# Products of gathered value rows taken four at a time in the second layer's attention stretch

### What is the reference?

```python
def peer(x, w_query, sub_keys, expert_u, expert_v):
    ...
    sc = jnp.einsum('thpc,hpnc->thpn', q, sub_keys).astype(jnp.float32)
    top_s, top_i = lax.top_k(sc, PEER_TOPK)
    ...
    expert = i1 * PEER_KEYS + i2
    gate = jax.nn.softmax(cand_s, axis=-1)
    def chunk(args):
        xc, ec, gc = args
        h = jnp.einsum('cd,chkd->chk', xc, expert_u[ec])
        coef = (gc * jax.nn.gelu(h.astype(jnp.float32))).astype(xc.dtype)
        return jnp.einsum('chk,chkd->cd', coef, expert_v[ec])
    ...

def reference(x, ...):
    h = x
    for i in range(DEPTH):
        j = i // 2
        if i % 2 == 0:
            h = h + stick_breaking_attention(rmsnorm(h, sb_norm[j]), sb_w_qkv[j], sb_w_o[j])
        else:
            h = h + sliding_window_attention(rmsnorm(h, sw_norm[j]), sw_w_qkv[j], sw_q_gain[j],
                                             sw_k_gain[j], sw_sinks[j], sw_w_o[j])
        h = h + peer(rmsnorm(h, ffn_norm[i]), peer_w_query[i], peer_sub_keys[i], peer_u[i], peer_v[i])
    return h
```

### Which lines change?

In slots 19 to 43 the v products of the unit before go by fours. The bounds of every call of `v_rows` are rounded down to multiples of four, so a group of four gathers is taken at the first place at which all four were asked for before: places 2, 4, 5 and so on of the old order that don't complete a four hold no product any more. In a four, all four arrivals are waited for, and the loop goes over the two halves outside and over the four gathers inside. The place of each gather is released with its second half. Elsewhere nothing changes.

```diff
--- before.py
+++ after.py
@@ -1089,6 +1089,24 @@
                                         stop=(k >= TOPK - GROUPS), skip_group_check=True)
                     ins.then_inc(v_slots_free, 1)
 
+            def unit_by_fours(n, k0, k1):
+
+                if k0 == 0:
+                    pe.wait_ge(acc_added, n)
+                for first in range(k0, k1, GROUPS):
+                    ks = range(first, first + GROUPS)
+                    for k in ks:
+                        pe.wait_ge(v_landed[k % SLOTS], 16 * (2 * n + k // SLOTS + 1))
+                    pe.wait_ge(weight_ready, n * TOPK + first + GROUPS)
+                    for c in range(HALVES):
+                        for k in ks:
+                            g = k % GROUPS
+                            ins = pe.matmul(acc[c][g * GROUP_ROWS:(g + 1) * GROUP_ROWS, :], weight[:, octet_of(k), :],
+                                            v_ring[:, k % SLOTS, c * BANK:(c + 1) * BANK], start=(k < GROUPS),
+                                            stop=(k >= TOPK - GROUPS), skip_group_check=True)
+                            if c + 1 == HALVES:
+                                ins.then_inc(v_slots_free, 1)
+
             pe.sem_inc(v_slots_free, SLOTS)
             pe.sem_inc(proj_done, PROJ)
             for c in (q_done, kv_done, pq_done, wo_done):
@@ -1168,7 +1186,10 @@
                 m = n - 1
 
                 def v_rows(k0, k1):
-                    if m >= 0:
+
+                    if NORM_SLOTS[2] <= n <= TURN_SLOTS[3]:
+                        unit_by_fours(m, GROUPS * (k0 // GROUPS), GROUPS * (k1 // GROUPS))
+                    elif m >= 0:
                         unit(m, k0, k1)
```

### What did one profiled run look like?

One profiled execution on the slowest core, in us unless ns is written; L12 is line 12 of the kernel. 1 busy time (PEld: TensorE's weight loads), 2 busy tenths in 40 slices (PEclk: granted clock), 3 DMA queues, 4 the chain that ended last, 5 costly groups with the idle time before them and its releaser, 6 DMA issues.

```text
span 3115.1 us, 31035 instructions
## 1 busy us (share of the span) xinstructions
PE 2459.0 (79%) x9168; PEld 1050.8 (34%) x9168; DVE 2326.9 (75%) x5659; ACT 632.5 (20%) x2156; POOL 1964.8 (63%) x2114
## 2 busy tenths in 40 slices
PE   8937888897777788788777878888777777778777
PEld 6634354453122233233322323433322222222211
DVE  2348877788777778888877878878877777777774
ACT  2312221323011122212311222222211011110111
POOL 1126766567777766576676666665677766677775
PEclk9968999999999999899999989999899999999999
DMA  9889999999999999999999999999999999999999
GB/s 290 276 295 391 406 409 392 390 392 396 410 409 410 409 403 345 393 404 393 384 409 410 402 360 365 401 402 352 357 409 409 410 410 410 410 409 408 407 397 346
DMA packets 378421, 1205.44 MB, mean 387 GB/s; under 512 B 37008, under 2 KB 96912, under 8 KB 374928
## 3 DMA queue, kind: packets, MB, share of 16 engines
q0 software_dynamic: 294912, 1073.87, 87.6%
q1 hardware_dynamic: 83344, 129.59, 12.2%
HBM read 1186.54 MB, written 35.65 MB: 392 GB/s over the span
## 4 chain that ended last, share of the span: by engine, by line
DMA 27%; PE 26%; DVE 25%; POOL 11%; issue 9%; SPq 1%; ACT 1%; DVEq 0%; ACTq 0%; POOLq 0%
DMA u_ring<-in_peer_u,expert 18%; PE acc L1087 11%; DVE u_ring L1471 9%; DMA v_ring<-in_peer_v,row_expert 7%; POOL v_ring L552 6%; POOL u_ring L552 5%; PE qk_bank L877 4%; PE vo_bank L884 1%; DVE h L1324 1%; DVE h L1479 1%; PE vo_bank L1018 1%; PE z_bank L930 1%; SPq L376 1%; PE vo_bank L957 1%; DVE x_cur L1467 1%
## 5 line engine op out<-in xcount | busy, mean ns | idle before, releaser
L1087 PE MATMUL acc<-v_ring,weight 128*32 128x512 f32 x4096 | 1539.2, 638 | 363.1 <-DMA v_ring<-in_peer_v,row_expert 307.0
L1471 DVE CUSTOM_DVE_ANT_0 u_ring<-u_ring,x_cur 128x1024 f32<-128x1024 f32 x1024 | 1226.1, 1218 | 398.6 <-DMA u_ring<-in_peer_u,expert 383.8
L552 POOL DMA_INDIRECT v_ring<-in_peer_v,row_expert x1024 | 972.9, 950 | 618.4 <-PE acc L1087 347.5
L552 POOL DMA_INDIRECT u_ring<-in_peer_u,expert x1024 | 974.6, 952 | 381.5 <-issue 265.4
L1087 PEld LDWEIGHTS acc<-v_ring,weight 128*32 128x32 f32 x4096 | 332.9, 114 | 1354.5 <-DMA v_ring<-in_peer_v,row_expert 697.9
L877 PE MATMUL qk_bank<-xT,peer_w 128*128 128x256 f32 x992 | 229.0, 385 | 0.0
L739 ACT ACTIVATE weight<-row_mask,row_coef 128x32 f32<-128x32 f32 x1024 | 224.1, 307 | 2.2
L877 PEld LDWEIGHTS qk_bank<-xT,peer_w 128*128 128x128 f32 x992 | 185.4, 192 | 48.4 <-issue 25.1
L722 ACT ACTIVATE gelu_exp<-g 128x16 f32<-128x16 f32 x64 | 13.6, 213 | 922.1 <-DVE g L1488 922.1
L1479 DVE TENSOR_TENSOR h<-acc,h 128x512 f32<-128x512 f32 x128 | 82.0, 682 | 38.4 <-PE acc L1087 38.4
L548 POOL TENSOR_SCALAR_AFFINE_SELECT work<-work 128x128 f32<-128x128 f32 x32 | 13.6, 438 | 137.1 <-ACT work L634 136.8
(11 more groups left out here) (214 smaller groups left out, 2463.6 us busy)
## 6 DMA issues: line engine op xcount, KB each, us to landing
peer_w<-peer_laid SPq DMA_DIRECT2D x26, 1152.0 KB, 8.4
peer_laid<-in_peer_w_query SPq DMA_DIRECT2D x16, 1024.0 KB, 7.8
u_ring<-in_peer_u,expert POOLq DMA_INDIRECT x1024, 13.6
v_ring<-in_peer_v,row_expert POOLq DMA_INDIRECT x1024, 13.6
wo<-in_sb_w_o SPq DMA_DIRECT2D x16, 512.0 KB, 5.6
w_queries<-in_sw_w_qkv SPq DMA_DIRECT2D x4, 2048.0 KB, 32.4
wo<-in_sw_w_o SPq DMA_DIRECT2D x32, 256.0 KB
w_queries<-in_sb_w_qkv SPq DMA_DIRECT2D x8, 512.0 KB, 5.0
```

What stands on the lines that cost most here:

```text
L552: pool.indirect_dma_start(ring[:, slot, :], None, table.rearrange("l e d -> (l e) d"), bass.IndirectOffsetOnAxis(ap=rows, axis=0), element ...
L1087: ins = pe.matmul(acc[c][g * GROUP_ROWS:(g + 1) * GROUP_ROWS, :], weight[:, octet_of(k), :], v_ring[:, k % SLOTS, c * BANK:(c + 1) * BANK] ...
L1471: dve.tensor_tensor_reduce(row, row, x_cur[:], 1.0, 0.0, ALU.mult, ALU.add, hid[:, n % 2, k:k + 1]).then_inc(u_slots_free, 1)
```

### How fast was the old version?

| | |
|---|---|
| measured time, median of 3 | 3119.79 us (3114.43 to 3121.3) |
| the profiled execution's own time | 3116.83 us |
| its span | 3115.1 us |
| TensorE, matmul | 2459.0 us, 79% of the span |
| VectorE | 2326.9 us, 75% |
| GpSimd | 1964.8 us, 63% |
| ScalarE | 632.5 us, 20% |
| bytes moved by DMA | 1205.44 MB, mean 387 GB/s |
| v products (L1087), matmul | 1539.2 us, 4096 records |
| v gathers on GpSimd (L552) | 972.9 us, 1024 issues, idle before them 618.4 us |

### What was expected?

The prediction took gathers on the DMA engines to bound the kernel nearly everywhere, with an attention chain holding it in two places. A gain of 19 - 6 = 13 us, plus some 2 us from milder dips, gave 3105 us, range 3090 to 3124.

### What happened to the run time?

Change in run time: -0.41%.

The changed kernel takes 3108.14 us (median of 5 runs, 3103.16 to 3108.81), the kernel before 3119.79 us; the ratio is 0.9959, with a 95% interval of 0.9946 to 0.9971. By the two medians that is 11.7 us less, by the ratio, which is made from all the runs, 12.8 us. The time is inside the forecast range and 3 us above its centre.

What follows compares the result with a forecast made beforehand.

Steps and rivals of the forecast that it cites:

- the gain is capped by the DMA engines: Second layer's attention: gathers bound the kernel nearly everywhere, so only what starves the DMA engines can shorten it.
- a chain shorter by 6 us in each of 16 attention slots: TensorE-VectorE chain: stops of about 6.8 us go, less some 0.6 us of ScalarE copy; 96 us of TensorE time.
- 19 us and 2 more from milder dips: Four low DMA windows lack 0.09 to 0.16 of 40 us, together 19 us; milder dips give some 2 us.
- two places short of work: Second layer's attention: DMA share falls to 0.87 to 0.94 in only two places, against 1.03 elsewhere.
- a third of it is lost to the later release of ring places: Attention slots: v ring slots come free later, so a third of the gain is taken back, 19 - 6 = 13 us.
- 1.94 us for a four: v products on TensorE: four gathers ready together take 1.94 us, about the time of one, writing four different column groups.
- an early release delayed by some 5 us: Attention slots: first two v ring slots are held some 5 us longer, until four landed and the q projection is done.
- The TensorE time saved: 16 attention slots: 6 us off the chain in each, 96 us of TensorE time.

### Why was the prediction right, and where a step of it failed?

**The main cause, shown.** The gain comes from where TensorE's v products stand (a slot is the work on one of 64 units of the mixer; the change touches slots 19 to 43, in 16 of which attention runs as well). The old order put single gathers of 1.9 to 3.6 us between the steps of the attention, on a chain that crosses VectorE and TensorE; rounding the places to fours takes most of them out. From 1240 to 2260 us VectorE's waits for the attention's products fell from 102.3 to 50.8 us. With the new places alone and the old loop, one gather at a time, the kernel took 3101.84 us, a ratio of 0.9939 to the kernel before, against 0.9959 for the whole change. That the new loop sends four gathers through TensorE together is not the cause: this run gave back 169 of the 235 us of TensorE time that the fours save (897 us busy in the stretch, 728 with the fours, 964 before) and was faster. The other 66 us stay saved by the places themselves, as products that stand together overlap in the old loop too, and no run shows fewer stops without this overlap. With only gathers 8 to 15 moved to fours, most of whose stops lie between the attention steps, it took 3102.67 us; with only gathers 0 to 7 moved, 3126.87 us, slower than before, and VectorE's waits stayed at 103.1 us.

**That the gain is capped by the DMA engines: right.** The prediction saw a chain shorter by 6 us in each of 16 attention slots, but credited only the time in which the DMA engines lacked work, 19 us and 2 more from milder dips. The slots show both. The two that shrank most, 20 and 34, became 4.8 and 5.2 us shorter. The first three slots of two of the attention's runs became 10.7 and 11.1 us shorter, and the two slots after them 8.0 and 7.9 us longer, at a DMA share (the busy share of the 16 DMA engines) of 1.04 in the fourth attention slot. The packets' own time, added up over the 16 DMA engines and divided by 16 (the shares of the DMA queues, 100.6% of 1209.2 us and 101.5% of 1197.4 us), is 1216 us in slots 19 to 44 before and 1215 us after. Where the engines are never short, in slots 45 to 62, the same sum is 785.3 us in 767.0 us of time, a factor of 1.024; so the stretch can hardly be shorter than 1216 / 1.024 = 1188 us, an estimate from these rows. (Single slots that also load small weights reached 1.04 and 1.05, so the true floor may lie somewhat lower.) It took 1209.2 us before, so some 21 us were to be had. The best runs came near the floor: 1188.6 us with fours in the attention slots only, 1190.8 us with the new places and the old loop. The changed kernel took 1197.4 us. That the prediction's 19 + 2 us meets this figure is in part luck: it knew two places short of work and missed a third. Slots 21 and 22 stood in the kernel before at shares of 0.96 and 0.98, which against 1.024 is about 5 us, an estimate, where it had 2 us for all milder dips:

```profile
1210.20:1259.20 49.00, 41.73 (x187) 20.42 (x186) 40.65 (x104) 13.44 (x44) 30.74 (x33) 0.93 0.98 353
```

The net gain was 2.7 us there (slots 20 to 24), 3.2 us at the first of its two places (slots 34 to 38) and 7.1 us at the second (slots 39 to 44).

**That a third of it is lost to the later release of ring places: the size was near, but the place was wrong and a second cost was missing.** The prediction took back 6 us because the v places of the ring, the buffers that the gathers of v rows land in, come free later in the attention slots. GpSimd's wait for TensorE was the same over the stretch, 148.3 us before and 149.3 us after. With four places released together, but one gather worked on at a time, the kernel took 3100.62 us (0.9942), no more than the 3101.84 us with single releases. The late release cost something in one place, slot 43, which holds no attention pair: slots 43 and 44 together took 85.3 us before, 88.2 us after, and 83.2 us when only the attention slots went by fours. They also took 88.7 us with the new places and the old loop, so this is the work of the places and not of the fours.

The missing cost is the idle TensorE. The prediction took 1.94 us for a four from the profile, the time of fours at the full clock. Waiting for all four arrivals lets TensorE idle 5.3 us at a time on average from 1240 to 2260 us and 12.5 us at most; its granted clock in the stretch fell from 0.94 to 0.76, the lower level being 1.2 of 2.4 GHz, and a four behind such a wait took up to 3.64 us, with the attention behind it. The changed kernel with TensorE kept at work by products with zeros during the wait had a clock of 0.91, a four of 1.92 us, and took 3099.22 us (0.9934), and it still started every real four only when its last gather had landed. The intervals of the two ratios just touch. Of the 9 us between the two times 5.5 us lie in the stretch and 3.2 us ahead of it, where the kernels are the same. With slots 43 and 44 taken out, the lengths of the stretch go roughly as its clock:

| kernel, all with the new places at least in part | clock, slots 19 to 44 | slots 19 to 42, us |
|---|---|---|
| the whole change | 0.76 | 1109.2 |
| fours for gathers 8 to 15 only | 0.83 | 1105.7 |
| fours in the attention slots only | 0.85 | 1105.4 |
| one gather at a time, single releases | 0.89 | 1102.2 |
| one gather at a time, released by fours | 0.90 | 1105.0 |
| the whole change, with products by zeros | 0.91 | 1103.1 |

So the idle wait and its clock cost some 4 to 7 us. The direction is the same in all five runs, but each length is that of one execution, and the last three differ by 3 us among themselves.

The Trainium skill describes this in "TensorE: Matmul & The Clock Gate", section "HAM oscillation — how this bites in real kernels": short bursts of matmuls parted by waits for DMA make the clock fall back again and again, so that each burst starts slow. The traces agree: bursts of 1.90 us after idles of 0.66 us in the kernel before, bursts of 3.45 to 3.64 us after idles of 5.25 to 7.41 us in the same DMA-paced slots after.

**The loss from the early half is real.** The prediction's fear, an early release delayed by some 5 us, is seen when only gathers 0 to 7 are moved: 5 to 7 us more. Part of it is slot 43, where gathers 4 and 5 come to stand behind TensorE's wait for a normalised tile (8.8 us in that run) and the slot takes 45.2 us instead of 41.6. With the whole change slot 43 has a wait of 10.5 us and takes 43.3 us; with fours in the attention slots only it takes 39.6 us, and the kernel 3102.16 us, 6 us less than the changed kernel. Why the delay of the early half costs nothing that can be seen in the other slots once the late half moves too stays open.

**The TensorE time saved was put too low.** The prediction counted 96 us, from the attention slots' chain alone; the stretch shows 963.6 - 728.1 = 235 us, as the fours also join gathers that used to land and be worked on one by one in the other slots. It changed nothing in the sum: 169 us of it came back with one gather at a time, and the kernel did not become slower.

### What carries over to other kernels?

Where a kernel paced by its gathers carries a dependent chain through some slots, look for what stands between the chain's steps on an in-order engine, and credit at most the time in which the DMA engines lack work: here some 21 us (an estimate) of the 96 us by which the chain was thought to shrink. Look for those places through the whole stretch, slot by slot. Moving work off the chain and batching it are two changes; the first gave the whole gain, and the second, which brought TensorE's busy time in the stretch from 897 down to 728 us, cost a little. And look at every place that a rounding moves: one behind a wait of 10.5 us cost some 5 us. Before work is gathered into bursts on TensorE, ask what the waits between the bursts do to its clock, and take the price of a burst from a row that follows such a wait.

### What did the hardware show that was not expected?

- Gathers that are ready together overlap on TensorE in either loop: a four took 1.94 us in the old loop, gather by gather, and 1.92 us in the new one, half by half. The order of the loops brought nothing. Five gathers together took 3.62 us, which fits that only neighbours that write different groups of 32 rows overlap (with one gather at a time and release by fours):

```profile
1262.01 3.62 PE L1087 MATMUL acc<-v_ring,weight 128*32 128x512 f32 x20
```

- Matmuls by zeros, added while TensorE waited, kept the granted clock of the stretch at 0.91 and made the stretch 5.5 us shorter, not longer.
- Slots in which the small weights are loaded show a full DMA share at fewer bytes: 1.04 at 386 GB/s in slot 37, where slots with gathers alone show 1.02 to 1.03 at 409 GB/s. A rate below the best is not yet a sign of idle DMA engines; the share tells.
